# Square sums chained on Pool, two output chunks at a time in tile B's down stages, and a shared final apply

**Trace summary.** The page is one execution under the profiler, slowest core; times in us unless marked ns, Lnnn a source line. Parts: engine busy times, 40 slices in busy tenths (PEclk is TensorE's granted clock), DMA queues, the critical chain, the costliest instruction groups (busy, mean ns, idle before and its releaser), DMA issues.

```text
span 824.9 us, 13394 instructions; the slowest of 8 cores (822.3 to 824.9 us)
## 1 busy us (share of the span) xinstructions
PE 794.3 (96%) x4140; PEld 773.7 (94%) x4140; DVE 565.1 (69%) x840; ACT 357.9 (43%) x593; POOL 313.1 (38%) x414
## 2 busy tenths in 40 slices
PE   5999999999999999999999999999999999999994
PEld 4799999999999999999999998999999999999984
DVE  3788866877746774677654766785886876677466
ACT  3813244645104551454446555225552142355464
POOL 3121124344313441245433675224254154255443
PEclk9999999999999999999999999999999999999998
DMA  9773535162463236333616125884475956546534
GB/s 259 230 213 87 144 91 147 59 204 102 154 185 103 78 80 201 101 105 103 197 61 202 45 82 175 270 249 137 125 237 178 330 167 184 185 168 203 167 101 166
DMA packets 36068, 129.33 MB, mean 157 GB/s; under 512 B 4224, under 2 KB 6912, under 8 KB 35232
## 3 DMA queue, kind: packets, MB, share of 16 engines
q0 software_dynamic: 30928, 107.38, 43.2%
q1 hardware_dynamic: 5072, 21.10, 8.1%
HBM read 119.44 MB, written 9.88 MB: 157 GB/s over the span
## 4 chain that ended last, share of the span: by engine, by line
PE 84%; DVE 6%; issue 3%; ACT 3%; DMA 2%; POOL 1%; DVEq 0%; ACTq 0%; POOLq 0%; SPq 0%
PE PS L318 84%; DVE H L176 2%; DMA R<-xT 2%; DVE SCR L176 1%; DVE R L173 1%; ACT SCR L170 1%; DMA WS<-wst 1%; ACT PS L170 1%; DVE SCR L173 1%; POOL R L173 0%; DVE R L176 0%; ACT H L170 0%; DVE GB L173 0%; POOL HSU L180 0%; ACT RS L170 0%
## 5 line engine op out<-in xcount | busy, mean ns | idle before, releaser
L318 PE MATMUL PS<-H,WS 128*128 128x418 f32 (+3 forms) x2720 | 529.8, 353 | 6.6 <-ACT SCR L170 2.0
L318 PEld LDWEIGHTS PS<-H,WS 128*128 128x128 f32 x2720 | 509.5, 189 | 16.8 <-issue 10.8
L176 DVE SCALAR_TENSOR_TENSOR SCR<-PS,VEC,SCR 128x832 f32<-128x832 f32 (+3 forms) x288 | 247.3, 873 | 75.0 <-ACT SCR L170 58.6
L318 PE MATMUL PS<-GB,WS 128*128 128x416 f32 (+1 forms) x1280 | 253.1, 350 | 2.4 <-DVE SCR L176 2.2
L318 PEld LDWEIGHTS PS<-GB,WS 128*128 128x128 f32 x1280 | 238.2, 188 | 5.5 <-issue 3.8
L173 POOL TENSOR_TENSOR GB<-SCR 128x832 fp32r<-128x832 f32 (+3 forms) x72 | 112.2, 1559 | 202.4 <-DVE SCR L176 194.6
L170 ACT ACTIVATE SCR<-PS,VEC 128x832 f32<-128x832 f32 (+3 forms) x144 | 125.4, 875 | 116.8 <-PE PS L318 116.4
L285 POOL DMA_DIRECT2D WS<-wst x204 | 111.8, 551 | 164.4 <-PE PS L318 143.3
L173 DVE TENSOR_TENSOR R<-PS,R 128x416 f32<-128x416 f32 (+3 forms) x128 | 84.0, 688 | 61.6 <-PE PS L318 60.7
L176 DVE SCALAR_TENSOR_TENSOR H<-R,VEC,PS 128x416 fp32r<-128x416 f32 (+1 forms) x80 | 47.8, 636 | 34.0 <-ACT PS L170 34.0
L170 ACT ACTIVATE SCR<-SCR 128x832 f32<-128x832 f32 (+4 forms) x76 | 52.8, 699 | 41.7 <-DVE SCR L176 41.7
(11 more groups left out here) (65 smaller groups left out, 277.9 us busy)
## 6 DMA issues: line engine op xcount, KB each, us to landing
WS<-wst POOLq DMA_DIRECT2D x188, 512.0 KB, 5.6
yT<-R SPq DMA_DIRECT2D x4, 1664.0 KB, 9.2
WS<-wst POOLq DMA_DIRECT2D x16, 384.0 KB, 4.0
R<-xT SPq DMA_DIRECT2D x2, 1664.0 KB, 11.4
R<-xT SPq DMA_DIRECT2D x6, 416.0 KB, 7.6
R<-xT SPq DMA_DIRECT2D x3, 832.0 KB, 12.6
GB<-pT POOLq DMA_DIRECT2D x5, 416.0 KB, 4.9
SCR<-xT SPq DMA_DIRECT2D x1, 1664.0 KB, 12.7
```

Source lines behind the costliest of these rows:

```text
L176: P.op("dve", (lambda e: e.scalar_tensor_tensor(out=out, in0=in0, scalar=scalar, in1=in1, op0=op0, op1=op1)), r=r, w=w)
L318: ins = e.matmul(o, l, m, start=st, stop=sp)
```

**Starting point.**

| what | value |
|---|---|
| median of 3 runs | 826.2 us (825.91 to 826.24) |
| profiled execution | 826.45 us, span of its slowest core 824.9 us |
| spans of the cores | 822.3 to 824.9 us |
| mean granted TensorE clock of the cores | 0.993 to 0.996 |
| PE busy | 794.3 us (96%), 4140 matmuls |
| DVE busy | 565.1 us (69%) |
| ACT busy | 357.9 us (43%) |
| POOL busy | 313.1 us (38%) |
| chain that ended last | PE 84%, DVE 6%, issue 3%, ACT 3%, DMA 2%, POOL 1% |

**Task.**

```python
def rmsnorm(x, g):
    x32 = x.astype(jnp.float32)
    y = x32 * lax.rsqrt(jnp.mean(x32 * x32, axis=-1, keepdims=True) + EPS)
    return (y * g.astype(jnp.float32)).astype(x.dtype)

def layer(r, p, ...):
    h = rmsnorm(r, g_mix)
    proj = h @ w_in
    u = proj[..., :POOL_WIDTH]
    bg, cg, hv = jnp.split(proj[..., POOL_WIDTH:], 3, axis=-1)
    y_pool, pool_new = pool_mix(u, pool_prev, pos, w_pool, pool_scale)
    conv_y, conv_new = causal_dwconv(cg * hv, conv_prev, conv_w, conv_b)
    r = r + jnp.concatenate([y_pool, bg * conv_y], axis=-1) @ w_out
    h2 = rmsnorm(r, g_ffn)
    up, ffn_new = causal_dwconv(h2 @ w_up, ffn_prev, ffn_conv_w, ffn_conv_b)
    a, v = jnp.split(up, 2, axis=-1)
    r = r + (jax.nn.silu(a) * v) @ w_down
    gate = jax.nn.sigmoid(rmsnorm(r, g_ple) @ w_ple_gate)
    r = r + gate * (p @ w_ple_proj)
    return r, ...
# the output is rmsnorm(r, g_final)
```

**Patch.** Norm gets a chain: the first `chain` squares are added one after the other into the first, and one matmul with ones sums the result. The norms of the output projection and of the last down part use a chain on Pool of 8 squares, of 5 in a tile's last block; block 3's first norm uses one of 8. Block 4's first norm, and the gate norms of blocks 0 to 2, add four pairs on DVE. The norm of the previous block is finished after step 6, not 3, of the next block's k loop, and its applies move from hooks -1, 1, 2, 3 to 0 to 4. Tile B's first two down parts take output chunks in twos, not 3, 2, 2, 1. History copies go from Pool to ACT; four squares of block 2 go from ACT to DVE. In the last block one square goes to Pool, and two of the eight final applies are split into an early scaling by ACT and a multiply on Pool, for which a second Exp writes the root to SBUF. The diff is cut to its core.

```diff
@@ class Norm
+    self.chain = chain
 def square(self, k):
-    if k in self.alt:
-        tt(ap, x, x, ALU.mult, r=[xk], w=[key])
+    if k in self.alt or self.eng2:
+        tt(ap, x, x, ALU.mult, r=[xk], w=[key], eng=self.eng2 or "dve")
     else:
         act(ap, x, AF.Square, r=[xk], w=[key])
     self.done_sq.append((ap, key))
-    if k >= 2 * self.pairs:
+    if k < self.chain:
+        a0, k0 = self.done_sq[0]
+        if k:
+            tt(a0, a0, ap, ALU.add, r=[k0, key], w=[k0], eng=self.eng)
+        if k == self.chain - 1:
+            self.pend.append((a0, k0))
+    elif k >= 2 * self.pairs:
         self.pend.append((ap, key))
+def pair_last(self):
+    if self.pairs == 4:
+        self.pair(3, "dve")
+def total(self):
+    return 8 - self.pairs - (self.chain - 1 if self.chain else 0)
@@ history, HSU
-    pcopy(o, HSU[:, g:g + 1, :], r=["HSU"], w=[rows[g].key])
+    act(o, HSU[:, g:g + 1, :], AF.Copy, r=["HSU"], w=[rows[g].key])
@@ conv_unit: tile A, j == 0, blocks 0 and 1
-bcg = grp("cg", 2)
+bcg = grp("cg", 2, j == 0 and S[0] == 0)     # apart: one pe_run for each block
@@ proj_block
-if oc > kout + 1:
+if oc > kout + 1 and not norm.chain:
     norm.mm()
@@ spread
-for oc, ks in ((-1, (0, 1, 2)), (1, (3, 4)), (2, (5,)), (3, (6, 7))):
+for oc, ks in ((0, (0,)), (1, (1, 2)), (2, (3, 4)), (3, (5, 6)), (4, (7,))):
     hk[oc] = [lambda k=k: apply_h(nm, gcol, k) for k in ks]
-return hk, {3: [nm.finish]}
+return hk, {6: [nm.finish]}
@@ down_sub
-for gi, ocs in enumerate(((0, 1), (2, 3), (4, 5), (6, 7)) if len(subs) > 1 else
-                         ((0, 1, 2), (3, 4), (5, 6), (7,))):
+for gi, ocs in enumerate(((0, 1), (2, 3), (4, 5), (6, 7))):
@@ gate_block
-nm = Norm(b, sq_G(GSLOT[b]), pairs=0 if b == LASTB else 3)
+nm = Norm(b, sq_G(GSLOT[b]), pairs=0 if b == LASTB else 4 if b < 3 else 3)
 if oc:
+    if final:
+        nm.eng2 = "pool"
     nm.square(oc - 1)
+    nm.eng2 = None
@@ tile A, first norms
-n2 = Norm(2, sq_G(2, range(8)))
+n2 = Norm(2, sq_G(2, range(8)), alt=(0, 1, 2, 3))
-n3 = Norm(3, sq_spare)
+n3 = Norm(3, sq_spare, chain=8, eng='pool')
-hk[2] = [lambda: n3.finish(True)]
+hk[3] = [lambda: n3.finish(True)]
-n4 = Norm(4, sq_G(0), src=x4_src)
+n4 = Norm(4, sq_G(0), src=x4_src, pairs=4, eng='dve')
@@ output projection
-nm = Norm(b, sq_H(b), pairs=3, eng='pool')
+nm = Norm(b, sq_H(b), chain=5 if bi == len(blks) - 1 else 8, eng='pool')
-up(q, S, w3[q], mid=[pr.finish], ...)
+up(q, S, w3[q], mid=[lambda: pr.finish(lastt)], ...)
@@ last down part
-nm = Norm(b, sq_H(b), pairs=2 if bi == len(blks) - 1 else 3, eng='pool')
+nm = Norm(b, sq_H(b), chain=5 if bi == len(blks) - 1 else 8, eng='pool')
@@ gate, tile B's last block: applies of the block before
-hk[0] += [fp.finish]
+hk[1] += [fp.finish]
-for i in range(2, 6):
+for i in range(3, 7):
     md[i].append(q.pop(0))
     hk[i].append(q.pop(0))
+hk[4] += [lambda b=b: scaled(b, 1)]
+hk[6] += [lambda b=b: scaled(b, 4)]
@@ tile A's end
 fl.square(7)
+fl.pair_last()
@@ tile B's end
 fin.square(7)
-fin.finish()
+fin.close(AF.Ln, fin.in_sbuf())
+...
+act(fin.rs, LN, AF.Exp, r=[lnk], w=[fin.rk], scale=-0.5)
+act(RP, LN, AF.Exp, r=[lnk], w=[rpk], scale=-0.5)
 for q, (k0, k1) in enumerate(((0, 3), (3, 5), (5, 7), (7, 8))):
     for k in range(k0, k1):
-        apply_y(fin, k)
+        if k in PK:                       # PK = (1, 4)
+            tt(Rb(b, k), scr(pscr[k], (b,))[:, 0, :], RP, ALU.mult,
+               r=[("scr", pscr[k]), rpk], w=[rkey(b, k)], eng="pool")
+        else:
+            apply_y(fin, k)
```

More of the change, by code:

```diff
@@ L353, in build_program, with __init__ @@
         class Norm:
-            def __init__(self, b, sq, alt=(), src=None, pairs=0, eng=None):
+            def __init__(self, b, sq, alt=(), src=None, pairs=0, eng=None, chain=0):
                 self.pairs = pairs
+                self.chain = chain
                 self.eng = eng
@@ L362, in __init__ @@
                 self.cnt = 0
+                self.eng2 = None
                 self.done_sq = []
@@ L390, in mm @@
                     ap, key = self.pend.pop(0)
-                    st, sp = self.cnt == 0, self.cnt == 7 - self.pairs
+                    st, sp = self.cnt == 0, self.cnt == self.total() - 1
                     self.cnt += 1
@@ L402, in close @@
                 self.mm(8)
-                assert self.cnt == 8 - self.pairs
+                assert self.cnt == self.total()
                 self.rs, self.rk = dst
@@ L445, in sq_spare @@
         def sq_spare(k):
-            kk, o = 6 + k % 2, k // 2 % 3
+            q = k if k < 6 else k - 5
+            kk, o = 6 + q % 2, q // 2
             return GB[:, kk, o * BW:o * BW + BW], ("GB", kk, o)
@@ L657, in conv_unit, with grp @@
             n = BN[S[0]]
-            def grp(which, halo):
+            def grp(which, halo, apart=False):
                 bk = banks(len(S))
                 l, w_ = lhs[which], wk[which]
+                if apart:
+                    for bi, b_ in enumerate(S):
+                        mm(bk + bi, (b_,), l, lambda b, k: Hb(b, k, halo), lambda b, k: hrk(b, k, halo), 8, [w_],
+                           halo=halo)
+                    return bk
                 mm(bk, S, l, lambda b, k: Hb(b, k, halo), lambda b, k: hrk(b, k, halo), 8, [w_], halo=halo)
                 return bk
-            bcg = grp("cg", 2)
+            bcg = grp("cg", 2, j == 0 and S[0] == 0)
             CG = next_scr()
@@ L813, in gate_block @@
                 if oc:
+                    if final:
+                        nm.eng2 = "pool"
                     nm.square(oc - 1)
-                if oc in (3, 5, 7) and oc // 2 - 1 < nm.pairs:
+                    nm.eng2 = None
+                if oc in (3, 5, 7) and nm.pairs:
                     nm.pair(oc // 2 - 1, "dve")
@@ L912, in build_program @@
                     u_evac(b, 0, bk, rws, (2, 3))
-                    run(late.get(b, ()))
                     if b == 3:
                         for g in range(4):
-                            pcopy(HSU[:, g:g + 1, :], rws[g].at(BN[b] - 16, BN[b]), r=[rws[g].key], w=["HSU"])
+                            act(HSU[:, g:g + 1, :], rws[g].at(BN[b] - 16, BN[b]), AF.Copy, r=[rws[g].key],
+                                w=["HSU"])
+                        run(late[b])
                         for g in range(4):
@@ L981, in build_program @@
                             if si == 0:
-                                up(q, S, w3[q], mid=[pr.finish], pre=applies(apply_h, pr, GF, (0, 1)),
+                                up(q, S, w3[q], mid=[lambda: pr.finish(lastt)], pre=applies(apply_h, pr, GF, (0, 1)),
                                    post=[applies(apply_h, pr, GF, range(2, 8))])
@@ L1003, in build_program @@
                 if t == 0 and pi == 1:
-                    nrm["n1", 3] = n3 = Norm(3, sq_spare)
+                    nrm["n1", 3] = n3 = Norm(3, sq_spare, chain=8, eng='pool')
                     hk[0] = [lambda k=k: n3.square(k) for k in range(4)]
-                    hk[1] = [lambda: n3.mm(4)] + [lambda k=k: n3.square(k) for k in range(4, 8)]
-                    hk[2] = [lambda: n3.finish(True)]
+                    hk[1] = [lambda k=k: n3.square(k) for k in range(4, 8)]
+                    hk[3] = [lambda: n3.finish(True)]
                 if t == 1 and pi == 0:
@@ L1025, in build_program @@
                     if bi == 1:
-                        nrm["n1", 4] = n4 = Norm(4, sq_G(0), src=x4_src)
+                        nrm["n1", 4] = n4 = Norm(4, sq_G(0), src=x4_src, pairs=4, eng='dve')
                     for q in range(4):
@@ L1049, in build_program, with scaled @@
             fin = None
+            PK, pscr = (1, 4), {}
+            def scaled(b, k):
+                pscr[k] = next_scr()
+                kept["scr"].add(pscr[k])
+                act(scr(pscr[k], (b,))[:, 0, :], Rb(b, k), AF.Identity, r=[rkey(b, k), "VEC"],
+                    w=[("scr", pscr[k])], scale=vcol(GFIN + k))
             for bi, b in enumerate(blks):
@@ L1069, in build_program @@
                     fp = fin
-                    hk[0] += [lambda fp=fp: fp.square(7)]
+                    hk[0] += [lambda fp=fp: seq_do(lambda: fp.square(7), fp.pair_last)]
                     if t == 0:
@@ L1099, in build_program @@
                 fin.square(7)
-                fin.finish()
                 b = fin.b
+                fin.close(AF.Ln, fin.in_sbuf())
+                LN, lnk = fin.rs, fin.rk
+                slot = next_rs()
+                RP, rpk = RS[:, slot, 0:BN[b]], ("rs", slot)
+                fin.rs, fin.rk = PS[:, fin.bank, 0:BN[b]], ("ps", fin.bank)
+                act(fin.rs, LN, AF.Exp, r=[lnk], w=[fin.rk], scale=-0.5)
+                act(RP, LN, AF.Exp, r=[lnk], w=[rpk], scale=-0.5)
                 for q, (k0, k1) in enumerate(((0, 3), (3, 5), (5, 7), (7, 8))):
                     for k in range(k0, k1):
-                        apply_y(fin, k)
+                        if k in PK:
[3 more added lines that the diff above has]
```

(1 more changed line is left out.)

**Forecast.** The prediction took TensorE to bound the kernel, busy for 794.3 of 824.9 us. Its terms summed as 826.2 - 10.5 - 1 - 1.1 + 2 = 815.6 us, with a range of 811.0 to 821.0 us.

**Outcome.** Run time went up by 2.3%.

The changed kernel took 845.34 us (median), the kernel before 826.03 us: the ratio is 1.0234, 95% interval 1.0222 to 1.0245. So it is slower by about 19 us, although TensorE runs 44 matmuls fewer.

The account below looks back on a forecast made before the run.

Parts of the forecast that it names:

- The matmuls removed, put at 10.5 us: TensorE's stream: matmuls with ones fall from 120 to 76; the 44 removed worth 8.6 to 13.6 us, taken as 10.5.
- That should fit: Pool's chains: seven adds take 7.5 us against a 64-matmul block's 12.5 us, sum wanted about 5 us after its last matmul.
- The turn from tile A to tile B, put at 2 us lost: DVE's new pair add waits for the last square ahead of eight applies; 2 us allowed, other late applies included.
- The bank waits in tile B's down stages, put at 1 us saved: PE waits up to 1.5 us for DVE to read banks; four at once instead of six save about 1 us.
- The end, put at 1.1 us saved: At the very end, applies take about 0.55 us each on DVE; two in parallel on Pool save about 1.1 us.
- The way to a slower kernel, by Pool's late chains, at about 830 us: Pool, behind weight issues, finishes chains late; some ten norms each hold TensorE 1.5 us: about 830 us; slower's chance 0.08.

**Why the prediction was wrong.**

The main cause: new pauses of TensorE in tile A's output projection and last down part, because DVE reads PSUM banks too late, cost more than the removed matmuls gave, and behind them several cores run some 160 us at a granted clock of 0.81. On cores without that stretch the kernel took about 832 us instead of 823; on cores with it about 842 us. With block 4's pair adds and the new norm order (Pool's chains, the finish after step 6, the later applies) both undone, and all else of the change kept, the kernel took 824.4 us in seven of nine executions, a ratio of 0.9977 to the kernel before. These two parts hold 34 of the 44 removed matmuls, so they were to give 6.7 us and cost 11 us on a core without the stretch (832.5 us against some 821.5).

*The matmuls removed, put at 10.5 us.* The count was right: 4096 matmuls instead of 4140. At 0.196 us for a dense one that is 8.6 us; how much of it came in was not measured apart, since the pauses lie in the same blocks. On a core that kept its clock otherwise, TensorE was busy for 791.2 us instead of 792.8, half-clock time behind the pauses included, and idle for 41.4 us instead of 30.2.

*"That should fit."* This is the step that failed. It set Pool's chain of adds, 7.5 us, against a block of 64 matmuls, 12.5 us, with the sum wanted later than before, and Pool did keep up between whole blocks. It left out DVE, which must read the PSUM banks that the next matmuls need. By finishing a norm after step 6 of the next block instead of 3, the change left TensorE 36 matmuls, 6.9 us, in which DVE had to do eight adds out of PSUM and eight applies, which took from 114.93 to 123.57 us. In the output projection that made a pause of 1.89 us ahead of the next block; with the old norm order put back (chains, finish and applies together) it was gone. At that projection's end a further 1.59 us went to a Pool chain whose adds take turns with weight-load issues of 0.57 us in Pool's queue.

*Block 4's pair adds.* The prediction counted the matmuls they save and gave them no price on DVE; its 2 us for the turn of the tiles was for another pair add. These stand in DVE's order ahead of bank reads and wait for a square from ACT, itself behind a square that waits for DVE. Together with the late finish that made a pause of 4.86 us before tile A's third block, and 1.79 us at the turn to the gate. With the pair adds alone undone the first fell to 2.38 us and the kernel to about 830 us; with the old norm order alone restored it fell to 2.87 us and the kernel to 830.4 us, both in the executions without the stretch.

*The clock, which the sum did not have at all.* The granted clock was 0.50, the level of 1.2 GHz, in the 2 us behind the long pause, and 189 matmuls instead of 212 ran in 40 us on a core at 0.81. Whether pauses alone do it was tried on the kernel before: with multiplies put on DVE so that bank reads came late once, a pause of 6.36 us cost 8 us; with two pauses, of 4.96 and 1.81 us, two of four executions took 844.6 and 844.7 us, with two cores at a mean clock of 0.957, where the kernel before had no core under 0.991 in seven executions on the same chip. So the change's own load is not needed for it. Pauses do not bring it every time, and they are not shown to be the only way: with both parts undone one execution of nine still took 839.11 us, with two cores at 0.956. The Trainium skill ("TensorE: Matmul & The Clock Gate", Part 1) has both lower states: half clock after idle time, which agrees with the 0.50 here, and a third state of 13/16 that a peak-current limit sets for a whole die. The trace has the figure, 0.81, but differs in the rest: in one execution cores 2 and 3 had it and cores 0 and 1 of the same die did not. What picks the cores, and why pauses bring it on, stays open.

*The turn from tile A to tile B, put at 2 us lost.* The sum allowed this for a pair add of the gate's norm that waits ahead of eight applies. What the trace shows near there is a longer wait for ACT's bank reads in tile B's input projection, 3.39 us instead of 2.01, and half clock behind it, 2.7 us together on a core that kept its clock otherwise. The wait was 3.46 us with both parts undone too. Which of the parts then left brings it (the history copies that now stand in ACT's queue, the later finish of block 3's first norm, the pair add) was not tried.

*The bank waits in tile B's down stages, put at 1 us saved.* From the start of the last matmul ahead of it to the start of the first behind it, the first down part shrank from 25.06 to 24.55 us on core 6. In the second, with six chunks of k, two output chunks at once leave less work ahead of the last one, and TensorE waited 1.69 us for Pool's product: it grew from 19.07 to 20.04 us. So the two together cost about 0.5 us instead of saving 1.

*The end, put at 1.1 us saved.* The applies did shrink, from 4.49 us of DVE to 3.39 on core 6. But the early scaling on ACT stands ahead of the last Tanh, so that the last sum reached ACT 4.5 us after the last weight matmuls had started, before 3.9; and from the last apply to the end of the span it took 4.4 us instead of 3.7. The gain was given back.

*The way to a slower kernel, by Pool's late chains, at about 830 us.* The direction and near enough the size on a core with its clock were there, at a chance of 0.08, but that the size came near is luck: it was worked out for Pool's adds, most of the waiting was for DVE and ACT, and the clock's 10 us were not seen.

**What to carry to other kernels.**

Before a finish is moved later in a matmul stream, add up what the evacuating engine must do between the finish and the moment when TensorE wants the banks back, not only what the engine that makes the sum must do. An add that waits for another engine must not stand ahead of bank reads in the same queue, however short it is. A pause of a few microseconds on all cores of a chip is not priced by its length: one of 6.36 us cost 8 us, and with pauses of 4.96 and 1.81 us two executions of four lost 11 us more to a lower clock.

**What the runs showed of the hardware.**

The granted clock had a level between 0.50 and 1.00, namely 0.81. In the two profiled executions of the changed kernel it began near 441 us on each core that had it (0 to 5 in one; 2, 3, 6 and 7 in the other), behind the long pause, which every core had, and before the pause at the turn to the gate; it ended between 602 and 604 us while TensorE stayed busy. It cost a core about 10 us. Some core had a mean clock below 0.96 in all 16 executions of the changed kernel, in 3 of 6 without block 4's pair adds, in 3 of 4 with the old norm order, in 2 of 9 with both undone, in 2 of 4 and 2 of 4 of the kernel before with one and with two added pauses, and in 1 of the 21 executions of the kernel before that have their cores on record; in the other 20, dense on all eight cores, no core was under 0.991.

DVE's add of two SBUF operands took 1.31 us at 432.04 us, while an add ran on Pool, and 0.58 us at 435.91 us, while Pool's own took 1.50 instead of 1.08 us. With no Pool add beside it, at 451.31 us, DVE's took 0.58 us. The Trainium skill ("GPSIMD Engine Reference", section 1, Specifications) says that the two engines share their SBUF interfaces and contend where DVE reads two SBUF operands; these rows agree, though no run took one of the two engines' adds away.
